# A diffusion layer: keys and values decompressed for two heads at once, the Fourier result kept in DRAM, conditioning inside the first stage

**Profile.** How to read it: one execution, slowest core, us unless ns; L and a number is a source line. 1 busy time by engine, 2 the same in 40 slices (tenths; PEclk the granted TensorE clock), 3 DMA queues, 4 the chain that set the end, 5 groups by cost and what they waited for, 6 DMA issues and landing times. The chain is left out here.

```text
span 2786.7 us, 45759 instructions
## 1 busy us (share of the span) xinstructions
PE 2514.6 (90%) x13598; PEld 2084.3 (75%) x13599; DVE 1880.2 (67%) x3334; ACT 1489.5 (53%) x2694; POOL 1237.3 (44%) x1149
## 2 busy tenths in 40 slices
PE   5999777999999999999999799983499999999990
PEld 3899764687878787878787678862388989989880
DVE  2444474788888888888888644338767667676653
ACT  2444232578877787878787622221055555455433
POOL 0333200578777777878788623322011222212214
PEclk8999898899999999999999999985599999999995
DMA  6222200000000000000000133332178778787747
GB/s 214 66 72 71 68 13 25 19 23 22 24 23 23 22 23 23 23 22 23 22 22 26 55 109 111 113 111 51 32 206 209 208 180 225 182 205 209 180 105 288
DMA packets 248596, 254.03 MB, mean 91 GB/s; under 512 B 20800, under 2 KB 212272, under 8 KB 248176
## 3 DMA queue, kind: packets, MB, share of 16 engines
q1 hardware_dynamic: 227872, 202.35, 24.1%
q0 software_dynamic: 10752, 38.05, 6.5%
q10 hardware_dynamic: 9808, 11.68, 1.2%
HBM read 196.15 MB, written 56.07 MB: 91 GB/s over the span
## 5 line engine op out<-in xcount | busy, mean ns | idle before, releaser
L129 POOL TENSOR_TENSOR probT_lo<-probT,probT_hi 128x512 fp32r<-128x512 f32 x640 | 818.7, 1288 | 249.9 <-ACT probT_hi L1455 211.6
L1259 DVE TENSOR_REDUCE chunk_max<-A_ps 128x1 f32<-128x512 f32 x640 | 437.0, 684 | 147.3 <-PE A_ps L1251 134.6
L1452 ACT ACTIVATE probT<-S_ps 128x512 f32<-128x512 f32 x640 | 382.1, 597 | 194.1 <-PE S_ps L1361 160.5
L1514 DVE TENSOR_TENSOR sum_ps<-sum_ps,probT 128x512 f32<-128x512 f32 x608 | 417.8, 687 | 10.5 <-ACT probT L1452 9.9
L1455 ACT CAST probT_hi<-probT 128x512 fp32r<-128x512 f32 x640 | 397.4, 621 | 20.3
L2194 POOL DMA_INDIRECT s_acc<-ys,idx x48 | 79.9, 1664 | 463.5 <-DVE ys L2327 395.3
L1251 PE MATMUL A_ps<-k_hi,q_hi 96*128 96x512 f32 x640 | 263.4, 415 | 12.6 <-DVE k_lo L129 7.6
L1399 PE MATMUL O_ps<-probT_hi,v_hi_lo 128*128 128x512 f32 x640 | 265.4, 415 | 0.0
L1359 PE MATMUL S_ps<-q_hi,k_hi 97*128 97x512 f32 x640 | 259.9, 406 | 3.4 <-issue 2.3
L1401 PE MATMUL O_ps<-probT_lo,v_hi_lo 128*128 128x512 f32 x640 | 254.9, 398 | 1.5 <-POOL probT_lo L129 1.5
L1360 PE MATMUL S_ps<-q_lo,k_hi 96*128 96x512 f32 x640 | 255.2, 399 | 0.0
(11 more groups left out here) (393 smaller groups left out, 5893.2 us busy)
## 6 DMA issues: line engine op xcount, KB each, us to landing
w_piece<-in_w_e_gate SPq DMA_DIRECT2D x64, 512.0 KB, 6.5
w_piece<-in_w_e_up SPq DMA_DIRECT2D x64, 512.0 KB, 7.3
w_piece<-in_w_e_down SPq DMA_DIRECT2D x64, 512.0 KB, 7.2
kpeT<-in_w_mod SPq DMA_DIRECT2D x32, 512.0 KB, 3.8
s_rows<-row SPq DMA_DIRECT2D x18, 520.0 KB, 3.0
s_acc<-kpeT SPq DMA_DIRECT2D x18, 512.0 KB, 2.6
z<-s_acc SPq DMA_DIRECT2D x18, 512.0 KB, 7.3
wm<-in_w_mod SPq DMA_DIRECT2D x8, 1024.0 KB, 11.8
```

What stands on the lines that cost most here:

```text
L129: return eng.tensor_tensor(lo, src, hi.bitcast(F32), ALU.subtract)
L1259: nc.vector.reduce_max(mx[:, i, c:c + 1], A_ps[s % 2][:], AX.X).then_inc(max_done, 1)
L1452: nc.scalar.activation(prob[s % RING][:], S_ps[s % 2][:], ACT.Exp, scale=SCALE).then_inc(exp_done, 1)
L1514: ins = nc.vector.tensor_tensor(sum_ps[:], sum_ps[:], prob[s % RING][:], ALU.add)
```

**Timings so far.**

| what | value |
|---|---|
| time, median of 3 runs | 2791.17 us |
| profiled execution: time, span | 2788.48 us, 2786.7 us |
| busy: PE, PEld, VectorE, ScalarE, GpSimd | 90%, 75%, 67%, 53%, 44% |
| first row of maxima (`kv_ps` from `neg_max`), just before the first step | starts 498.4 us |
| last exponential steps of latent attention | by 1580 us |
| key unit L1223: one matmul 64x512 in float32 | median 643 ns each |
| value unit L1228: four matmuls 128x64 | median 275 ns each |
| rounding and rest of a key unit (ScalarE, VectorE) | median 579 ns, 671 ns |
| GpSimd rest of the probabilities L129, 128x512, x640 | mean 1288 ns, 818.7 us in all |
| ScalarE in a step: exponential, rounding | mean 597 ns, 621 ns |
| VectorE in a step: maximum, sum | mean 684 ns, 687 ns |
| moved by DMA in 0 to 20, 20 to 40, 40 to 60, 60 to 80 us | 277, 149, 195, 174 GB/s |

**Task.**

```python
def rmsnorm(x, g):
    xf = x.astype(jnp.float32)
    out = xf * lax.rsqrt(jnp.mean(xf * xf, axis=-1, keepdims=True) + EPS)
    return (out * g.astype(jnp.float32)).astype(x.dtype)

def adaln(cvec, w_mod, b_mod):                       # w_mod 1024 x 6144
    m = jax.nn.silu(cvec) @ w_mod + b_mod
    return [t[:, None, :] for t in jnp.split(m, 6, axis=-1)]

def decompress(ckv, w_ukv):                          # per head 64 key and 64 value columns
    B, T, _ = ckv.shape
    kv = (ckv @ w_ukv).reshape(B, T, N_HEADS, QK_NOPE + V_HEAD)
    return kv[..., :QK_NOPE], kv[..., QK_NOPE:]

def latent_layer(x, mods, ckv_ctx, kpe_ctx, ang, lp):
    ...
    shift1, scale1, gate1, shift2, scale2, gate2 = mods
    h = modulate(rmsnorm(x, norm1_g), shift1, scale1)
    q_nope, q_pe, ckv, k_pe, f_in = mixing_inputs(h, w_in, q_norm_g, w_uq, kv_norm_g)
    ...
    k_nope_l, v_l = decompress(ckv, w_ukv)
    k_nope_c, v_c = decompress(ckv_ctx, w_ukv)
    ...
    attn = attend(q_nope, q_pe, k_nope, k_pe_all, v)
    fmix = fourier_mix(f_in, w_fmix)
    x = x + gate1 * (jnp.concatenate([attn, fmix], axis=-1) @ w_out)
    h2 = modulate(rmsnorm(x, norm2_g), shift2, scale2)
    x = x + gate2 * expert_choice(h2, w_router, w_e_gate, w_e_up, w_e_down)
    return x
```

**Patch.** The block `modulation` is gone; its loads, matmuls and transposes stand in the first block of `mixing_in`, in between the weight pieces, with `w_mod` staged in buffers that are filled later. The Fourier result goes to DRAM during context attention and is read back tile by tile in `mixing_out`. Weights and queries of both attentions are loaded during the Fourier stage. A unit now decompresses keys or values of two heads: ScalarE rounds the even head's half and copies the odd head's half to a stash in SBUF, and VectorE computes the even head's rest. Units are issued in the second head of a pair, for the next pair. In the first head of a pair, ScalarE rounds the stash and GpSimd computes its rest. Ahead of the first step the rotary rows are spread over ScalarE and GpSimd, and the value units stand between the first maxima.

```diff
-        modulation(nc, a, pers)
...
-            pers["fmixT"] = sbm("fmixT", [P, FW // P, NTOK])
-            fourier(nc, a, pers)
-            context_attention(nc, a, pers)
+            pers["a_w_k"], pers["a_w_v"] = sbm("w_uk_pair", [P, 2, NOPE]), sbm("w_uv_pair", [P, 2, VH])
+            pers["a_q_group"] = sbm("q_group", [QK, 4, P])
+            with ExitStack() as early:
+                pers["fmixT"] = early.enter_context(nc.sbuf_tensor("fmixT", [P, FW // P, NTOK], F32))
+                pers["c_w_ukv"] = early.enter_context(nc.sbuf_tensor("c_w_ukv", [P, H, NOPE + VH], F32))
+                pers["c_qT"] = early.enter_context(nc.sbuf_tensor("c_qT", [QK + 1, H, CTX], F32))
+                pers["c_loaded"] = early.enter_context(nc.semaphore("c_loaded"))
+                pers["a_w_loaded"] = mid.enter_context(nc.semaphore("a_w_loaded"))
+                pers["a_q_loaded"] = mid.enter_context(nc.semaphore("a_q_loaded"))
+                pers["sems"] += [pers["c_loaded"], pers["a_w_loaded"], pers["a_q_loaded"]]
+                fourier(nc, a, pers)
+                context_attention(nc, a, pers)
             attention(nc, a, pers)
...
+        wm = [F[:, 4 * n:4 * n + 4, :].rearrange("p a (b c) -> p (a b) c", c=BC) for n in range(4)]
+        wm += [v[:, 0:DK * BC].rearrange("p (k c) -> p k c", c=BC) for v in (ckvT, kpeT)]
+        wm += wm[0:2]
...
+            def load_block(n):
+                if n >= 6:
+                    sp.wait_ge(block_done, n - 5)
+                sp.dma_start(wm[n], w_m[:, :, n * BC:(n + 1) * BC]).then_inc(mw_loaded[n], 16)
+            for n in range(3):
+                load_block(n)
+                if n == 1:
+                    load_x(0)
             for i, (k, w, hi, _) in enumerate(pieces):
+                if i + 3 < NB:
+                    load_block(i + 3)
...
+            for n in range(NB):
+                if 4 <= n:
+                    w_rest(n - 4)
+                    if n == NB - 1:
+                        w_rest(4)
+                dve.wait_ge(block_done, n + 1)
+                nc.vector.tensor_copy(mrow[:, n * BC:(n + 1) * BC], mp[n % NPS][0:2, 0:BC]).then_inc(block_read, 1)
+                if n == 2:
+                    scale(0)
+            dve.wait_ge(vecT_copied, 1)
+            dve.wait_ge(modT_done, 1)
+            bias = vcol[:, VEC_BIAS:VEC_BIAS + SEGS * DK].unsqueeze(2).to_broadcast([P, SEGS * DK, 2])
+            nc.vector.tensor_tensor(mods[:, 0:SEGS * DK, :],
+                                    v_ps[:, 0:2 * SEGS * DK].rearrange("p (q k) -> p q k", k=2), bias, ALU.add)\
+                .then_inc(biased, 1)
+            dve.wait_ge(biased, 1)
+            scaled_gain(nc.vector, Chain(dve, chain, 2, 0).link, gs1, mods, vcol, 1, 2)
+            modulate(0)
...
+            def mods_transposed(n):
+                pe.wait_ge(block_read, n + 1)
+                for q in range(n * BC // P, (n + 1) * BC // P):
+                    last = nc.tensor.transpose(v_ps[:, 2 * q:2 * q + 2], mrow[:, q * P:(q + 1) * P], ident[0:2, 0:2])
+                return last
...
+            pe.wait_ge(silu_done, 1)
+            for n in range(NB):
+                pe.wait_ge(mw_loaded[n], 16)
+                for k in range(DK):
+                    last = nc.tensor.matmul(mp[n % NPS][0:2, 0:BC], scol[:, :, k], wm[n][:, k, :],
+                                            start=(k == 0), stop=(k == DK - 1))
+                last.then_inc(block_done, 1)
+                if n >= 1:
+                    mods_transposed(n - 1)
+            transpose_x(0)
+            mods_transposed(NB - 1).then_inc(modT_done, 1)
...
-            pe.wait_ge(cT_read, 2)
...
+            sp.dma_start(t["c_w_ukv"][:], a["w_ukv"][0].rearrange("c (h d) -> c h d", h=H)).then_inc(t["c_loaded"], 16)
+            for i in range(CT):
+                sp.dma_start(t["c_qT"][0:QK, :, i * P:(i + 1) * P], a["s_q"][i]).then_inc(t["c_loaded"], 16)
+            w_v = a["w_ukv"][0].rearrange("c (h d) -> c h d", h=H)
+            sp.dma_start(t["a_w_k"][:], w_v[:, 0:2, 0:NOPE]).then_inc(t["a_w_loaded"], 16)
+            sp.dma_start(t["a_w_v"][:], w_v[:, 0:2, NOPE:]).then_inc(t["a_w_loaded"], 16)
+            sp.dma_start(t["a_q_group"][:], a["s_q"][CT:CT + 4, :, 0, :].rearrange("n p q -> p n q"))\
+                .then_inc(t["a_q_loaded"], 16)
...
-            sp.dma_start(wt[:], a["w_ukv"][0].rearrange("c (h d) -> c h d", h=H)).then_inc(loaded, 16)
-            for i in range(CT):
-                src = a["s_q"][i].rearrange("p h q -> p h q")
-                sp.dma_start(qc[0:QK, :, i * P:(i + 1) * P], src).then_inc(loaded, 16)
+            for n in range(NT):
+                dst = a["s_acc"][n * P:(n + 1) * P, 0:FW].rearrange("p (c q) -> p c q", c=FW // P)
+                sp.dma_start(dst, t["fmixT"][:, :, n * P:(n + 1) * P]).then_inc(f_stored, 16)
+            sp.wait_ge(f_stored, 16 * NT)
...
-        w_h = sb("w_ukv_head", [P, NOPE + VH])
+        w_k, w_v, q_raw = t["a_w_k"], t["a_w_v"], t["a_q_group"]
+        k_stash, v_stash = sb("k_odd_head", [NOPE, KL]), sb("v_odd_head", [P, NS, VH])
...
+        FIRST_V = {2 * i + 1: NC + i for i in range(UNITS - NC)}
...
-        def unit_parts(u, par, ps):
+        def unit_parts(u, ps):
             if u < NC:
                 cols = slice(u * CH, (u + 1) * CH)
-                return ps[0:NOPE, :], khi[par][0:NOPE, cols], klo[par][0:NOPE, cols]
+                return (ps[0:NOPE, :], ps[NOPE:, :], khi[0][0:NOPE, cols], klo[0][0:NOPE, cols],
+                        k_stash[:, cols], khi[1][0:NOPE, cols], klo[1][0:NOPE, cols])
             tiles = slice((u - NC) * UV, (u - NC + 1) * UV)
-            return (ps[:, 0:UV * VH].rearrange("p (n d) -> p n d", n=UV), vv[par][:, tiles, 0:VH],
-                    vv[par][:, tiles, VH:])
-        def pe_unit(pe, u, heads, ps, ahead):
+            both = ps.rearrange("p (n b d) -> p n b d", n=UV, b=2)
+            return (both[:, :, 0, :], both[:, :, 1, :], vv[0][:, tiles, 0:VH], vv[0][:, tiles, VH:],
+                    v_stash[:, tiles, :], vv[1][:, tiles, 0:VH], vv[1][:, tiles, VH:])
+        def pe_unit(pe, u, pairs, ps, ahead):
             if u == 0:
-                pe.wait_ge(w_loaded, heads * 16 + 16)
-            pe.wait_ge(unit_split, heads * UNITS + u + 1 - ahead)
+                pe.wait_ge(w_loaded, pairs * 32 + 32)
+            pe.wait_ge(unit_split, pairs * UNITS + u + 1 - ahead)
             if u < NC:
-                nc.tensor.matmul(ps[0:NOPE, :], w_h[:, 0:NOPE], t["ckvT"][:, u * CH:(u + 1) * CH],
+                nc.tensor.matmul(ps, w_k[:].rearrange("p b d -> p (b d)"), t["ckvT"][:, u * CH:(u + 1) * CH],
                                  start=True, stop=True).then_inc(unit_done, 1)
             else:
                 for i in range(UV):
                     n = (u - NC) * UV + i
-                    last = nc.tensor.matmul(ps[:, i * VH:(i + 1) * VH], t["ckvT"][:, n * P:(n + 1) * P],
-                                            w_h[:, NOPE:], start=True, stop=True)
+                    last = nc.tensor.matmul(ps[:, i * P:(i + 1) * P], t["ckvT"][:, n * P:(n + 1) * P],
+                                            w_v[:].rearrange("p b d -> p (b d)"), start=True, stop=True)
                 last.then_inc(unit_done, 1)
-        def act_unit(act, u, par, heads, ps):
-            act.wait_ge(unit_done, heads * UNITS + u + 1)
-            src, hi, _ = unit_parts(u, par, ps)
-            nc.scalar.copy(hi, src).then_inc(unit_hi, 1)
-        def dve_unit(dve, u, par, heads, ps):
-            dve.wait_ge(unit_hi, heads * UNITS + u + 1)
-            src, hi, lo = unit_parts(u, par, ps)
-            split_lo(nc.vector, lo, src, hi).then_inc(unit_split, 1)
+        def act_unit(act, u, pairs, ps):
+            act.wait_ge(unit_done, pairs * UNITS + u + 1)
+            even, odd, hi, _, stash, _, _ = unit_parts(u, ps)
+            nc.scalar.copy(hi, even).then_inc(unit_hi, 1)
+            if u == 0 and (not is_int(pairs) or pairs > 0):
+                act.wait_ge(odd_split, pairs * UNITS)
+            nc.scalar.copy(stash, odd).then_inc(unit_stashed, 1)
+        def dve_unit(dve, u, pairs, ps):
+            dve.wait_ge(unit_hi, pairs * UNITS + u + 1)
+            dve.wait_ge(unit_stashed, pairs * UNITS + u + 1)
+            even, _, hi, lo, _, _, _ = unit_parts(u, ps)
+            split_lo(nc.vector, lo, even, hi).then_inc(unit_split, 1)
+        def act_odd(act, u, pairs):
+            act.wait_ge(unit_stashed, pairs * UNITS + u + 1)
+            _, _, _, _, stash, hi, _ = unit_parts(u, kv_ps[:])
+            nc.scalar.copy(hi, stash).then_inc(odd_hi, 1)
+        def pool_odd(pool, u, pairs):
+            pool.wait_ge(odd_hi, pairs * UNITS + u + 1)
+            _, _, _, _, stash, hi, lo = unit_parts(u, kv_ps[:])
+            split_lo(nc.gpsimd, lo, stash, hi).then_inc(odd_split, 1)
+        def wait_head(eng, j, hl, units):
+            if hl % 2:
+                eng.wait_ge(odd_split, (j + hl // 2) * UNITS + units)
```

(142 more changed lines are left out.)

56 lines of the change are left out of this document (33 added, 23 removed).

**Forecast.** TensorE was taken to bound latent attention, though not by much. The terms 28 + 14 + 9 + 14 - 2 gave 63 us gained, so 2728 us, 8 in 10 between 2700 and 2764 us.

**After the run.** New time over old: 0.9823, so faster.

The changed kernel takes 2743.2 us (2741.65 to 2745.08, 4 runs) against 2792.09 us (2791.15 to 2795.92, 4 runs): 48.9 us less, a ratio of 0.9823 with a 95% interval of 0.9806 to 0.984, so a gain of 1.8%. The spans of the two profiled executions are 2742.2 us and 2786.7 us, 44.5 us apart. The profiled execution of before (2788.48 us) was faster than the median of the four, and that of the changed kernel a little slower than its own, so 4.4 us of the 48.9 us can't be looked for in the traces.

A forecast was written before the change was run, and what follows sets the result against it.

The forecast's parts named there:

- "same": Outcome for the whole kernel, given chance 0.03, against 0.92 faster and 0.05 slower.
- The start: At the kernel's start, weights of conditioning and projections in one stream should save about 14 us.
- The early loads: Before context and latent attention, PE's waits of 10.7 us for context queries and 3.1 us for head weights go.
- The start of latent attention: Wait of 7.6 us for key rests goes, value units hide among first maxima, GpSimd's rotary rows hold: 9 us.
- Latent attention: Steady latent attention, bound by TensorE, gets 28 us shorter: 35 us kept of 52, about 7 us lost.
- The price of a head's units: In latent attention, units cost TensorE 13 us a head; removed from four heads, up to 52 us.
- The deductions: In latent attention, 35 us kept of 52 because of GpSimd's stash rests, then about 7 us lost in second heads.
- wider value units: In second heads of pairs, double-width value units and two ScalarE copies lose about 7 us, 0.1 us per matmul.
- GpSimd's rests of the stash: In first heads of pairs, ten stash rests bring GpSimd to 30 us a group, so 35 us of 52 kept.
- The Fourier result in DRAM: Its 4.7 MB store fits behind context attention and its loads are small: 2 us lost.

**Why the prediction came near, and where it missed.**

The kernel was forecast at 2728 us and measured at 2743.2 us, inside the range of 2700 to 2764 us: 48.9 us gained of 63 forecast. A gain of 1.8% is below the 2% from which a change is counted as faster here; that outcome, "same", had been given a chance of 0.03.

**The cause of the measured gain** is three parts of like size, each shown by a kernel that takes it back: conditioning inside the first stage is worth 18.8 us (2761.99 us without it), decompressing two heads at once 13.8 us (2757.02 us), and loading for both attentions during the Fourier stage 12.1 us (2755.31 us). They add up to 44.7 us, each of them good to about 5 us, as the kernel before differed by 5.1 us between the sets of runs compared. The traces bear them out: the stage of the projections ended 18.3 us later, latent attention took 19.7 us more at the full clock for a start 2.7 us earlier, and the first attention step came 12.1 us later. The rest was not told apart: the rotary rows and value units moved ahead of the first attention step are in it, and the scatter of the clock.

**The start** was forecast at 14 us, from a DMA share of 0.47 while the conditioning finished and a TensorE busy 3.9 us of the next 20. The mechanism held: in the stretch where the DMA engines had moved 149 GB/s they moved 367. The term was small by a fifth to a quarter: the first latent product came 13.5 us earlier and the last one 17.4 us.

**The early loads** were forecast at 14 us, the whole of two waits of TensorE for DMAs, 10.7 us for the context queries and 3.1 us for a head's weights; 12.1 us were measured. The first wait is not returned whole: 3.3 us of it turned into a wait of TensorE for its own sequencer, at the turn from one block to the next.

**The start of latent attention** was forecast at 9 us beside the 3.1 us wait. Both together gave 7.3 us. GpSimd's long rotary rows did hold the first step, as forecast. In the changed kernel, ScalarE's wait before the first exponential, then ScalarE's and GpSimd's timelines ahead of it:

```profile
ACT probT L1523 <- POOL k_lo L129: 2.8, 1, 2.8
```

```profile
455.82 0.62 ACT L1335 CAST q_hi<-q_group 96x512 fp32r<-96x512 f32 x1
```

```profile
456.61 1.27 POOL L129 TENSOR_TENSOR q_lo<-q_group,q_hi 96x512 fp32r<-96x512 f32 x1 [18.76 <-ACT q_hi L1335]
457.96 11.30 POOL L129 TENSOR_TENSOR k_lo<-kpeT,k_hi 32x2560 fp32r<-32x2560 f32 x2
```

What the forecast left out is ScalarE's ten copies into the stash, which no first step needs. They stand ahead of the rounding of the second query group (`q_hi`, 455.82 us). GpSimd stood idle for 18.8 us until that came, and its long rows, issued behind it, ended as the first exponential began. From the last matmul of context attention to the first exponential the changed kernel takes 37.5 us, and 32.3 us with units for one head at a time.

**Latent attention** is the step that failed: 28 us were forecast, 10.4 us came between the two traces, 20.9 us at the full clock. The price of a head's units was taken as 13 us, from 16 steps in one window of 27 us and 18 in another. Those counts hold steps that the window's edges cut. By their busy time (9.48, 10.35 and 10.07 us at 0.597 us a step) the three windows hold 15.9, 17.3 and 16.9 steps, about 10 us a head. And the window with units lay in groups that issue three of them, while the fourth group issues one and takes 32.1 us, no more than a group without. One of the two windows taken as free of units begins in such a fourth group. Whole periods give 135.2 us with units and 128.4 us without: 6.8 us a head, half of the forecast, and so 27 us where 52 stood.

The deductions were too large as well, and that the term still came to three quarters of the forecast at the full clock is partly luck. About 7 us were charged for wider value units, at 0.1 us for each of 60 matmuls (which is 6 us). No run shows that price: with 128 columns the median is the 275 ns that it was with 64, and such a head went from 135.2 to 134.2 us. In the view by tile of the changed kernel:

```profile
L1258 PE MATMUL kv_ps<-w_uv_pair,ckvT x128: 272/275/275, 452.1 to 1264.1; 128*128 128x128 f32 x128
```

GpSimd's rests of the stash were charged with 17 us in four heads. The sum beside it, 30 us of GpSimd's work in a group and as much of TensorE's, does not give that figure. With the rests left out, three heads took 6.0 us less. At the full clock 20.9 us were gained, confirmed by 19.7 us when the units went back to one head at a time.

The last 10.5 us are the half clock, 21.6 us before and 42.6 us after, of which the forecast had nothing. It hangs on a product of sixteen two-column matmuls in each group: with six of its eight steps left out, 5.3 us were left of the 42.6. Neither the paired units nor GpSimd's rests bring the difference: without the one or the other, 38.3 and 38.7 us remain. Whether something else in the change does is not shown. The kernel before was traced once, and with that product cut in both kernels they lie 49.7 us apart in their medians, hardly more than the 48.9 us of the uncut ones, which speaks for scatter between executions; the four other traces of the changed kernel with one part altered, at 33.3 to 38.7 us, speak against it.

**The Fourier result in DRAM** was forecast to cost 2 us. Its stores cost nothing that the trace shows: context attention takes 35.7 us in both. Its loads stand ahead of the weights of the output projection in the queue, and that stage's first product comes 19.5 us after the last exponential instead of 15.9 us, 3.6 us later. In both traces that product waits for these weights, but no run took the loads alone back. After it 5.1 us come back, 3 us of them because 6.3 us less of the output projection ran at half clock.

**What to carry to other kernels.**

Take the price of work inside a repeated group from whole periods, one with it and one without; windows shorter than the period, with the cut steps counted as whole, gave twice the true price here. Two stages that both load weights are worth joining when the DMA share falls while the first still computes: 18.3 us at the end of the stage here, for no work saved. When work moves from TensorE to the engines beside it, look at the one that is already near the period: GpSimd's 1.29 us a step left it little room, and its rests cost 2 us a head. When copies move ahead of a first step, look at what waits in order behind them: ten copies that nothing needed yet held GpSimd's rows, and these the first step.

**What the runs showed of the hardware.**

- The granted clock of TensorE fell from 2.4 to 1.2 GHz (1.00 to 0.50 in the windows) while TensorE was busy without a gap, 2.9 us after the start of sixteen two-column matmuls. With four of them in place of sixteen the half-clock time of latent attention fell from 42.6 to 5.3 us, and in the kernel before from 21.6 to 4.8 us. The Trainium skill, "TensorE: Matmul & The Clock Gate", section "HAM oscillation — how this bites in real kernels", ties such falls to idle gaps of TensorE between bursts of matmuls. The fall at the turn from the second pair of heads to the third fits that, with 2.16 us idle just before it in the kernel with the shortened product, though the kernel before was idle for 2.3 us there and kept the full clock. Those behind the two-column matmuls do not, as TensorE was issuing there, and the measurement decides.
- One kernel differs in its clock from one execution to the next: the kernel before took 2790.05 us at a mean clock of 0.935 and 2799.39 us at 0.930. So a few us between two kernels can be that alone.
- A value unit's matmul took 275 ns with 64 columns and 275 ns with 128.
- GpSimd's subtraction took 1288 ns for 512 columns on 128 partitions, and 11.30 us for two of 2560 columns on only 32 partitions, so 2.1 ns for each further column (5650 - 1288 ns over 2048), on a quarter of the partitions too. The Trainium skill, "GPSIMD Engine Reference", section "Elementwise — side-by-side cycle accounting", gives about 2.6 cycles an element at 1.2 GHz for two inputs. By that rule, 2.2 ns a column, the trace agrees.
